# A two-layer attention encoder: the layer-one output product in two halves of 512 columns, with layer two's norms and transposes between its tiles

### Which function is being tuned?

```python
for l in range(DEPTH):                                   # DEPTH = 2
    h = rmsnorm(x, norm_g[l])
    proj = jnp.einsum('bsd,de->bse', h, w_in[l])
    qa, ka, va, za, qb, kb, vb, zb, ga, gb = jnp.split(proj, split_idx, axis=-1)
    ya = chunked_relbias_attention(qa, ka, va, rel_bias[l])     # 8 heads of 64
    ya = jnp.einsum('bse,ed->bsd', ya * jax.nn.silu(za), w_a_out[l])
    yb = sliding_window_sink_gqa(rope(qb), rope(kb), vb, sinks[l])
    yb = jnp.einsum('bse,ed->bsd', yb * jax.nn.silu(zb), w_b_out[l])
    merged = jax.nn.sigmoid(ga) * ya + jax.nn.sigmoid(gb) * yb
    x = x + jnp.einsum('bsd,de->bse', merged, w_out[l])
return rmsnorm(x, final_g)
```

### What does the change do?

The output product of layer one goes in ten units, each one row tile by 512 columns: the first half of the columns for tiles 3 to 7, then the second half for the same tiles. Four weight blocks are moving operands together, so four slots have to lie side by side; the last four blocks get buffers of their own (`wo_raw`, `wo_hi`, `wo_lo`), loaded when the branch products have ended and rounded on ScalarE instead of GpSimd. Each tile of layer two has an inverse root of its own; after the unit of the second half for tile 4 and each later one, the transposes of the tile before stand in TensorE's stream. The value products of layer two take 512 columns, one piece for each tile. Two things change at the start of layer one as well: the gain row is fetched to one partition, spread over 128 by two matmuls with a row of ones and copied by ScalarE; and 22 matmuls of the identity by itself (`keep_busy`), whose result nothing reads, stand before and after the first transposes. The gain row of layer two and the first biases of layer two are loaded later than before, the first weights of layer two earlier.

```diff
 ROOTS = [(0, [3], 1), (0, [4], 2), (0, [5], 3), (0, [6, 7], 5), (0, [0, 1, 2], 8),
-         (1, [3, 4, 5], 26), (1, [6, 7], 28), (2, [7], 32)]
+         (1, [3], 14), (1, [4], 15), (1, [5], 16), (1, [6], 17), (1, [7], 18), (2, [7], 22)]
...
-          [("out", i) for i in range(KC)],
+          [("out", i) for i in (2, 3, 0, 1, 4, 5, 6, 7)],
...
+    if n < NW - 14:
+        return (2, 3, 4, 5, 0, 1)[(n - 18) % 6]
     if n < NW:
-        return (2, 3, 4, 5, 0, 1)[(n - 18) % 6]
+        return (4, 5, 2, 3, 0, 1, 4, 5, 2, 3, SLOTS + 4, SLOTS + 5, SLOTS + 6, SLOTS + 7)[n - NW + 14]
...
 def v_pieces(l, half, tiles):
+    if l == 1:
+        return [add_piece(1, "V", 0, t, [("vA", i) for i in range(4)], [t]) for t in tiles]
     return [add_piece(l, "V", half, t, [("vA", 2 * half), ("vA", 2 * half + 1)], [t]) for t in tiles]
...
-V_FIRST[1] = [n for t in HT[1] for half in range(2) for n in v_pieces(1, half, [t])]
+V_FIRST[1] = v_pieces(1, None, HT[1])
...
-O_UNITS = ([(c, t) for c in range(4) for t in ([3, 4, 5], [6, 7])], [(c, [7]) for c in range(4)])
+O_UNITS = ([(half, [t]) for half in range(2) for t in QT[0]], [(c, [7]) for c in range(4)])
...
+        wo_hi = at("wo_hi", [P, 4, KC, P], F32R, 156)
+        wo_lo = at("wo_lo", [P, 4, KC, P], F32R, 172)
+        wo_raw = at("wo_raw", [P, 4, KC, P], F32, 172)
...
-        junk = [at("junk0", [P, 2, D], F32, 128), at("junk1", [P, 2, 256], F32, 60), at("junk2", [P, 2, 256], F32, 102)]
+        junk = [at("junk0", [P, 2, D], F32, 128), at("junk1", [P, 2, 512], F32, 188), at("junk2", [P, 2, 256], F32, 102)]
         table = at("table", [DEPTH * HEADS, TW], F32, 136)
...
-        norm_row = [at("norm_row0", [P, D], F32, 96), at("norm_row1", [P, D], F32, 182)]
-
+        norm_row = [at("norm_row0", [P, D], F32, 96), at("norm_row1", [P, D], F32, 60)]
+
+        gain_0 = at("gain_0", [1, D], F32, 104)
...
+        OUT0_LATE = range(NW - 4, NW)
+
         def hi_engine(n):
-            return "act" if n <= 1 or (n >= BEFORE1 and n % 2) else "pool"
+            return "act" if n <= 1 or n in OUT0_LATE or (n >= BEFORE1 and n % 2) else "pool"
...
-        def w_pair(n, k):
-
-            return [w[:, slot(n):slot(n) + 2, k, :] for w in (w_hi, w_lo)]
+        def w_side(n, count, k):
+
+            s = slot(n)
+            if s < SLOTS:
+                return [w[:, s:s + count, k, :] for w in (w_hi, w_lo)]
+            return [w[:, 0:count, k, :] for w in (wo_hi, wo_lo)]
...
-            return o_done, max(f for f, u in enumerate(O_UNITS[0]) if u[0] == b // 2) + 1
+            return o_done, max(f for f, u in enumerate(O_UNITS[0]) if u[0] == b // 4) + 1
...
         def o_psum(l, f):
-            return flat(f % 4) if l == 0 else acc[:, (6, 7, 0, 1)[f], :]
+            return acc[:, ((0, 1, 6, 7, 5, 4, 6, 7, 5, 4), (6, 7, 0, 1))[l][f], :]
...
                 elif n >= NW:
-                    sp.wait_ge(o_done, len(O_UNITS[0]))
                     sp.wait_ge(ht_ps, HT0[1] + 2)
+                elif n >= NW - 4:
+                    sp.wait_ge(yo_done, 2 * KC)
...
+            sp.dma_start(gain_0[:, :], norm_g[0:1]).then_inc(norm_in, 16)
             load_x(0, HT[0][0])
-            sp.dma_start(norm_row[0][:, :], norm_g[0:1].to_broadcast([P, D])).then_inc(norm_in, 16)
...
             steps(0)
-            for n in range(LATE0, NW - 2):
+            for n in range(LATE0, NW - 4):
                 load(n)
-                if n == LATE0 + 8:
-                    sp.wait_ge(yg_l, 2 * HP)
-                    sp.dma_start(norm_row[1][:, :], norm_g[1:2].to_broadcast([P, D])).then_inc(norm_in, 16)
             sp.wait_ge(yo_done, 2 * KC)
-            for t in QT[0]:
+            for i, t in enumerate(QT[0]):
                 load_x(1, t)
+                if i in (1, 2):
+                    load(NW - 6 + 2 * i)
+                    load(NW - 5 + 2 * i)
+            load(NW)
+            load(NW + 1)
             sp.wait_ge(mg_l, KC)
+            sp.dma_start(norm_row[1][:, :], norm_g[1:2].to_broadcast([P, D])).then_inc(norm_in, 16)
+            for n in range(NW + 2, NW + 6):
+                load(n)
+            sp.wait_ge(sq_done, 18)
             for h in range(HEADS, HEADS + BIAS_BUFS):
                 load_bias(h)
-            for n in range(NW - 2, LOADS1):
+            for n in range(NW + 6, LOADS1):
                 load(n)
             steps(1)
...
-                    pe.wait_ge(x_new, 7 if n % 3 == 0 else 8)
+                    pe.wait_ge(x_new, (9, 7, 8)[n % 3])
...
-                        mm = mm3(bank(n)[:, 256 * j:256 * j + 256], [v[:, k, :] for v in h_rows(t)],
-                                 w_pair(x.blocks[0], k), k == 0, k == KC - 1)
+                        wide = P * len(x.blocks)
+                        mm = mm3(bank(n)[:, wide * j:wide * j + wide], [v[:, k, :] for v in h_rows(t)],
+                                 w_side(x.blocks[0], len(x.blocks), k), k == 0, k == KC - 1)
...
             def out_products():
-                for f, (c, tiles) in enumerate(O_UNITS[0]):
-                    n = W[0, "out", 2 * c]
-                    pe.wait_ge(*split_done(n))
-                    pe.wait_ge(*split_done(n + 1))
-                    if f < 4:
-                        pe.wait_ge(*((sig_done, 2 * 7 + 1) if f == 0 else (mm_done, 3 * 7 + (1 if f == 1 else 2))))
+
+                for f, (half, (t,)) in enumerate(O_UNITS[0]):
+                    if f % 5 == 0:
+                        for i in range(4):
+                            pe.wait_ge(*split_done(W[0, "out", 4 * half + i]))
+                    if f < 6:
+                        pe.wait_ge(*((sig_done, 2 * 7 + 1 + f // 2) if f < 4 else (mm_done, 3 * 7 + 2)))
                     else:
                         pe.wait_ge(x_new, f - 3)
-                    for j, t in enumerate(tiles):
-                        rows = slice((t - NA) * P, (t - NA + 1) * P)
-                        for k in range(KC):
-                            if f == 0 and j == 0:
-                                pe.wait_ge(mg_l, k + 1)
-                            mm = mm3(o_psum(0, f)[:, 256 * j:256 * j + 256], [v[:, k, rows] for v in mg[0]], w_pair(n, k),
-                                     k == 0, k == KC - 1)
+                    rows = slice((t - NA) * P, (t - NA + 1) * P)
+                    for k in range(KC):
+                        if f == 0:
+                            pe.wait_ge(mg_l, k + 1)
+                        mm = mm3(o_psum(0, f), [v[:, k, rows] for v in mg[0]], w_side(W[0, "out", 4 * half], 4, k),
+                                 k == 0, k == KC - 1)
                     mm.then_inc(o_done, 1)
+                    if f >= 6:
+                        h_transposes(1, f - 6)
+
+            def keep_busy(times):
+
+                for _ in range(times):
+                    pe.matmul(acc[:, 7, 0:P], ident[:, :], ident[:, :], start=True, stop=True)
 
             pe.wait_ge(ident_s, 2)
+            keep_busy(6)
+            pe.wait_ge(masks_set, 1)
+            pe.wait_ge(norm_in, 16)
+            for h in range(2):
+                mm = pe.matmul(acc[:, 5 + h, :], ones[0:1, :].bitcast(F32), gain_0[:, 512 * h:512 * h + 512], start=True, stop=True)
+            mm.then_inc(gain_ps, 1)
+            keep_busy(4)
             h_transposes(0, 0)
+            keep_busy(12)
             piece(V_FIRST[0][0], 0, KC)
             h_transposes(0, 1)
             h_transposes(0, 2)
...
             out_products()
-            h_transposes(1, 0)
-            h_transposes(1, 1)
-            for i in range(len(HT[1])):
-                for half in range(2):
-                    piece(V_FIRST[1][2 * i + half], 0, KC)
-                if i + 2 < len(HT[1]):
-                    h_transposes(1, i + 2)
+            for i, n in enumerate(V_FIRST[1]):
+                if i == 1:
+                    h_transposes(1, 4)
+                piece(n, 0, KC)
             steps(1)
...
-                    src = ps[:, 0:256].rearrange("p (j u c) -> p j u c", j=2, u=2)
+                    src = ps[:, 0:P * len(x.blocks)].rearrange("p (j u c) -> p j u c", u=2, c=HD)
...
+                elif step == "gain":
+                    act.wait_ge(gain_ps, 1)
+                    act.activation(norm_row[0][:, :], acc[:, 5:7, :].rearrange("p b c -> p (b c)"), copy).then_inc(gain_set, 1)
...
             for f, (c, tiles) in enumerate(O_UNITS[0]):
                 act.wait_ge(x_new, f + 1)
-                for t in tiles:
-                    squares(1, t, 256 * c, 256, c)
-                if f == 6:
-                    root(ROOT1)
-            h_hi(1, 0)
-            root(ROOT1 + 1)
-            v1 = [("hi", 1)]
-            for i in range(len(HT[1])):
-                v1 += [("v", 2 * i), ("v", 2 * i + 1)] + ([("hi", i + 2)] if i + 2 < len(HT[1]) else [])
-            for step, i in v1:
-                if step == "hi":
-                    h_hi(1, i)
-                else:
-                    evac_hi(V_FIRST[1][i])
-                if (step, i) == ("hi", 4):
```

(87 more changed lines are left out.)

### What does the profiler show before the change?

One profiled execution on the slowest core, in us unless ns is written; L12 is line 12 of the kernel. 1 busy time (PEld: TensorE's weight loads), 2 busy tenths in 40 slices (PEclk: granted clock), 3 DMA queues, 4 the chain that ended last, 5 costly groups with the idle time before them and its releaser, 6 DMA issues.

```text
span 807.0 us, 13424 instructions; the slowest of 8 cores (797.6 to 807.0 us)
## 1 busy us (share of the span) xinstructions
PE 758.1 (94%) x5316; PEld 737.4 (91%) x5316; DVE 387.1 (48%) x974; ACT 287.9 (36%) x713; POOL 297.3 (37%) x282
## 2 busy tenths in 40 slices
PE   3899999899999899998999999999998999989986
PEld 2899999899999899998999999999998999968875
DVE  4774675655677796777411111112016246643322
ACT  4524565544555555554100111111113235433202
POOL 1324541331631646849355444443460033101000
PEclk9999999999999999999999999999999999989999
DMA  8324214111110121111223222226212153446880
GB/s 245 123 73 158 99 44 135 65 43 66 31 53 12 42 105 54 53 54 53 78 56 104 77 79 80 79 79 205 105 54 105 57 178 118 148 156 209 270 277 27
DMA packets 25262, 81.72 MB, mean 101 GB/s; under 512 B 3792, under 2 KB 3792, under 8 KB 25200
## 3 DMA queue, kind: packets, MB, share of 16 engines
q1 hardware_dynamic: 25200, 80.86, 30.9%
HBM read 80.28 MB, written 5.82 MB: 107 GB/s over the span
## 4 chain that ended last, share of the span: by engine, by line
PE 83%; DVE 7%; DMA 4%; POOL 2%; ACT 2%; issue 2%; SPq 0%; DVEq 0%; ACTq 0%
PE acc L789 19%; PE acc L790 19%; PE acc L791 19%; PE acc L834 7%; DMA w_raw<-weights 4%; PE acc L920 3%; PE acc L905 3%; PE acc L1053 2%; PE acc L880 2%; PE acc L1042 2%; PE acc L875 2%; PE acc L893 1%; PE acc L926 1%; PE acc L909 1%; PE acc L878 1%
## 5 line engine op out<-in xcount | busy, mean ns | idle before, releaser
L789 PE MATMUL acc<-hTb,w_hi 128*128 128x320 f32 x576 | 178.7, 310 | 0.7 <-DVE k L1385 0.7
L791 PE MATMUL acc<-hTb,w_lo 128*128 128x320 f32 x576 | 178.4, 310 | 0.0
L790 PE MATMUL acc<-hTb,w_hi 128*128 128x320 f32 x576 | 178.4, 310 | 0.0
L694 POOL TENSOR_TENSOR w_lo<-w_raw,w_hi 128x1024 fp32r<-128x1024 f32 x63 | 151.9, 2411 | 5.3
L688 POOL TENSOR_SCALAR w_hi<-w_raw 128x1024 fp32r<-128x1024 f32 x63 | 70.0, 1111 | 184.6 <-DMA w_raw<-weights 178.9
L789 PEld LDWEIGHTS acc<-hTb,w_hi 128*128 128x128 f32 x576 | 108.8, 189 | 1.0 <-issue 1.0
L790 PEld LDWEIGHTS acc<-hTb,w_hi 128*128 128x128 f32 x576 | 108.6, 189 | 0.0
L791 PEld LDWEIGHTS acc<-hTb,w_lo 128*128 128x128 f32 x576 | 108.6, 188 | 0.0
L743 POOL TENSOR_SCALAR s<-s,small 128x640 f32<-128x640 f32 (+1 forms) x48 | 37.6, 782 | 157.5 <-DVE small L1480 157.5
L789 PE MATMUL acc<-w_hi,hTb 128*128 128x256 f32 x296 | 85.7, 290 | 7.1 <-DVE hTb L1364 6.9
L791 PE MATMUL acc<-w_hi,hTb 128*128 128x256 f32 x296 | 84.8, 287 | 0.0
(11 more groups left out here) (196 smaller groups left out, 1601.8 us busy)
## 6 DMA issues: line engine op xcount, KB each, us to landing
w_raw<-weights SPq DMA_DIRECT2D x112, 512.0 KB, 4.3
bias<-bias_dram SPq DMA_DIRECT2D x16, 320.0 KB, 4.2
xt<-x SPq DMA_DIRECT2D x8, 512.0 KB, 14.1
bias_dram<-ext_dram SPq DMA_DIRECT2D x1, 2560.0 KB
xr<-x SPq DMA_DIRECT2D x5, 512.0 KB, 9.3
wx_raw<-weights SPq DMA_DIRECT2D x4, 512.0 KB, 9.3
bias_dram<-ext_dram SPq DMA_DIRECT2D x1, 1600.0 KB
norm_row<-norm_g SPq DMA_DIRECT2D x2, 512.0 KB, 6.2
```

What stands on the lines that cost most here:

```text
L694: pool.tensor_tensor(lo, raw, hi.bitcast(F32), ALU.subtract).then_inc(lo_pool, 1)
L789: pe.matmul(dst, stat[0], mov[0], start=first, stop=False)
L790: pe.matmul(dst, stat[0], mov[1], start=False, stop=False)
L791: return pe.matmul(dst, stat[1], mov[0], start=False, stop=last)
```

### What were the times without the change?

| | |
|---|---|
| time, median of 3 runs | 806.58 us (806.13 to 808.33) |
| the profiled execution | 808.79 us; span of its slowest core 807.0 us |
| spans of the eight cores | 797.6 to 807.0 us |
| granted TensorE clock, mean by core | 0.985 to 0.993 |
| busy: PE, PEld, DVE, ACT, POOL | 94%, 91%, 48%, 36%, 37% |
| chain that ended last | PE 83%, DVE 7%, DMA 4%, POOL 2%, ACT 2% |

### What happened to the run time?

Change in run time: -0.43%.

The changed kernel takes 804.99 us, the median of 20 runs, against 808.35 us for the kernel before in runs beside it; the ratio is 0.9957 with a 95% interval of 0.9944 to 0.9971, so 2.3 to 4.5 us faster, about 3.5. The forecast was 798.5 us, some 8 us faster, with 794 to 804. (In some executions the cores of one die run at a lower granted clock; the ratios and the experiments' times leave these out, and where the profiled execution was one of them, rows are from the other die.)

A forecast was written before the change was run, and what follows sets the result against it. TensorE was taken to bound the changed stretches; 4.5 us (wider matmuls) + 1.0 (idle time less late-weight wait) + 3.5 (start), about 9 us, less 1 for later waits, gave 798.5 us, range 794 to 804.

The forecast's parts named there:

- The stretch from the first output matmul to the end of the values: Layer one's output product through layer two's values: was to give 5.5 us, from wider matmuls and less idle time.
- The wider matmuls: Output product and layer two's values: 360 fewer matmuls at a fixed cost of 0.013 us each, about 4.5 us saved.
- Idle time between output product and values: TensorE idles 2.2 us there; a norm of about 5 us fits one 5.4 us unit, so 1.5 us should go.
- The late weight blocks: Output product: the last four blocks' lo parts finish about when the sixth unit starts, costing 0.5 us of wait.
- The start: Start of layer one: faster first value piece and earlier weights together save 3.5 us.
- The matmuls that only keep TensorE busy: Start of layer one: matmuls put into TensorE's 4.0 us wait bring the first value piece near the faster pace, 2 us.
- The gain row without a broadcast: Start of layer one: the broadcast no longer sits before the weights, for which ScalarE waited 3.1 us; another 1.5 us.
- What later waits take back: Later in the kernel: waits take back 1 us of the summed gain of about 9 us.

### Why was the prediction wrong?

The main cause: the new order of the output product saved its matmul time, but it also made TensorE wait 2.1 us for late weights and 2.3 to 3.9 us for a norm that VectorE could not finish, because GpSimd was splitting weights at the same time, and it ran 6 to 12 matmuls at the lower clock behind these waits. The stretch from the first output matmul to the end of the values, forecast to get 5.5 us shorter, went from 94.8 to 94.3 us. With the old start and all the rest of the change the kernel took 0.9998 times the time before (0.9983 to 1.0013): in the slowest core's time output product and values gave nothing that can be measured. With the norm's three small products rewritten to one SBUF input beside a per-partition scalar, and the rounding of the late weights moved one unit earlier, the changed kernel took 0.9855 (0.9835 to 0.9874) times the time before, and the stretch 86.2 to 87.3 us: what had been lost was in these waits.

- **The wider matmuls, forecast 4.5 us: right.** A straight line through 0.119 us at 256 columns and 0.147 at 320 gave 0.23 us at 512; the trace shows 0.227. The fixed cost of 0.013 us per matmul that the forecast multiplied does not come out of 0.119, which gives 0.007; it comes out of 0.120, the distance that these matmuls have in the timeline of the kernel before (18 starts in 2.16 us), and twice 0.120 less 0.227 is 0.013 too. The Trainium skill, page "TensorE: Matmul & The Clock Gate", section "Back-to-back issue gap", gives columns over 2.4 GHz plus 2.5 ns for a matmul by itself, and 131 ns for 512 columns in a sustained stream; the trace agrees with the slope of the first, shows about 13 ns beside it (0.227 less 0.213 us), and does not agree with the second.
- **Idle time between output product and values, forecast 1.5 us less: this step failed.** The forecast held that a norm of about 5 us fits into one unit of 5.4 us. It took that length from the timeline of a time when GpSimd did nothing that disturbs it. In the changed kernel, on the profiled core, the first norm took 9.2 us from residual to scaled tile: three products of one element took 2.11, 0.97 and 2.21 us instead of 0.16, each ending with a GpSimd instruction, while no transfer was under way. With GpSimd held back until that tile was scaled they took 0.16 us and the second tile's were stretched instead; with one SBUF input beside a per-partition scalar they took 0.2 us while GpSimd went on. The Trainium skill, page "SBUF — State Buffer", section "Who interferes with whom", says that a VectorE instruction with two SBUF inputs contends with a GpSimd instruction that reads SBUF, and that the later one waits for the other's end; all of these runs agree. The trace of the kernel before showed it in small: 0.35 us for one of these products beside GpSimd's short bias additions.
- **The late weight blocks, forecast 0.5 us of wait: the size was off.** They held the sixth unit for 2.1 us on every core. The chain was the one named (ScalarE after the fourth unit's squares, then 4.7 us of two lo parts on GpSimd), but it ended 2.1 us after the unit could have started. It was not the transfers: with the rounding one unit earlier that wait was gone on all cores.
- **The clock, not in the forecast for this part.** An idle TensorE was seen to cost at the start, yet waits in the middle were counted at their length only. Behind them matmuls of 512 columns stood 0.43 us apart, the level of 1.2 GHz, instead of 0.23, and this added 1.2 to 2.5 us a core. The Trainium skill, page "TensorE: Matmul & The Clock Gate", section "What's actually happening", says that the array falls to 1.2 GHz when it idles; the trace agrees.
- **The start, forecast 3.5 us: its size is not contradicted, but one of its two parts failed.** The two kernels that differ in the start alone are 3.3 us apart by their ratios, uncertain by some 1.6, and 2.0 us at the first output matmul in the median of the cores. The matmuls that only keep TensorE busy, forecast 2 us, did their share: the first value piece took 2.9 us instead of 5.0. The gain row without a broadcast, forecast 1.5 us, did not bring the first piece forward: it starts at 15.4 to 16.3 us on the eight cores, before at 13.7 to 15.9. On the profiled core the weights were rounded 0.75 us sooner, but two matmuls with ones took 3.8 us at the lower clock (2.0 to 2.2 on four other cores), so the scaling started 1.2 us later; and by core the piece then stood 0.3 to 2.0 us behind its last input, because the identity matmuls ahead of it were not finished. What the traces show won is that the cores are alike: the second piece starts at 21.9 to 22.7 us, before at 21.5 to 25.0, and 1.2 us earlier in the median. If the start is worth the full 3.5 us, that sum is luck.
- **What later waits take back, forecast 1 us:** nothing of it was seen; in the profiled executions the way from the end of the values to the end of the kernel took 158.0 to 160.7 us by core, before 158.1 to 164.2.

The sum, for the stretch from the first output matmul to the end of the values: 94.8 us before and 94.3 us with the change; without the two waits 86.2 to 87.3. The waits and the slow matmuls that were counted are about 7 of these 7 to 8 us; the rest was not followed up. That the stretch without waits saves 8 us and not the 5.5 forecast is mostly because about 3 us of old idle time go (1.0, 1.3 and 0.7 us for the last part of the merge, the first tile's lo part and a scaling), not 1.5.

### What carries over to other kernels?

When a change moves a chain of small VectorE instructions, look at what GpSimd does at its new place, not at the old: one instruction with two SBUF inputs can wait for a whole GpSimd pass over a weight block, and writing it with a per-partition scalar instead took about 3.9 us off here. Where matmuls only keep TensorE busy, check that they end before the next real inputs are ready: here the last of them stood in front of a piece whose inputs had been ready for 0.3 to 2.0 us (fewer of them were not tried). When a change makes an order tighter, price each new wait at its length plus the slower matmuls behind it, and check the last producer of the chain (here ScalarE's place in its own order, not the transfer). A measured gain of nearly zero can be a full gain and a full loss in the same stretch: undo the parts one by one before the change is given up.

### What was not expected of the hardware?

A product of one element per partition on VectorE took 2.2 us beside GpSimd's tensor_tensor, 14 times its 0.16 us, and a scaling that takes 1.28 us undisturbed, started ahead of GpSimd's next instruction, stretched that one from 2.4 to 3.25 us, so the hold goes both ways. A wait of 2.1 us was followed by the lower clock on some cores and not on others of the same execution: with the norm's products rewritten, three of eight cores ran eight matmuls at 0.43 us behind it and five ran none.
